# Block two's norms: squares summed on TensorE one block at a time, the table load a stage earlier, the weight split behind the root

### What is the reference?

```python
def second_block(x, ...):                      # x is 512 tokens x 1024
    for layer in range(2):
        h = rmsnorm(x, norm_mix_pre[layer])
        m = attention_mixer(h, ...) if layer % 2 == 0 else recurrent_mixer(h, ...)
        x = x + rmsnorm(m, norm_mix_post[layer])
        h = rmsnorm(x, norm_ffn_pre[layer])
        f = (silu(h @ w_gate) * (h @ w_up)) @ w_down
        x = x + rmsnorm(f, norm_ffn_post[layer])
# rmsnorm(x, g) = x * rsqrt(mean(x*x) + 1e-6) * g, over the 1024 channels
```

### What does the change do?

PE sums the squares of each of the eight channel blocks by itself (`pe_sum`), one after the matmuls of each of blocks 0 to 6, and the last one ahead of the matmuls of block 7; the pairwise adds on DVE go away. The table load of `Ramp.act` and of `post_norm` moves into the `before` part of `squares_beside`, which runs first in every stage that has one. In the ramp, the rounding of weight unit 1 comes behind the first root on ACT, and its remainder behind the first block of x on DVE.

```diff
--- before.py
+++ after.py
@@ -269,6 +269,8 @@
 
             pe.wait_ge(S("w_split"), st["g0"] + 2)
             for k in range(8):
+                if k == 7:
+                    ramp.pe_sum(pe, 7)
                 pe.wait_ge(*ramp.ready(k))
                 for u in range(2):
                     pe.matmul(accs[u], whi[:, u, k, :], rhs[0][:, k, 0:n], start=k == 0, stop=False)
@@ -276,10 +278,9 @@
                     ins = pe.matmul(accs[u], whi[:, u, k, :], rhs[1][:, k, 0:n], start=False, stop=k == 7)
                     if k == 7:
                         ins.then_inc(S("w_used"), 1)
-                if k % 2 and k > 1:
-                    ramp.pe_pair(pe, k // 2 - 1)
+                if k < 7:
+                    ramp.pe_sum(pe, k)
                 yield
-            ramp.pe_pair(pe, 3)
             yield
 
         def pe_stage(pe, st):
@@ -677,7 +678,10 @@
             def zero(v):
                 v.memset(total[:], 0.0)
                 v.drain()
-            return st, total, dict(dve=zero)
+
+            def table(a):
+                a.preload_act_table_set("natural_log_exp_and_others")
+            return st, total, dict(dve=zero, act=table)
 
         def norm_buffers(name):
 
@@ -692,7 +696,6 @@
             summed, rooted, xnew = (Signal(f"post_{n_}", c) for n_, c in (("summed", 1), ("rooted", 1), ("x", NB)))
 
             def act(a):
-                a.preload_act_table_set("natural_log_exp_and_others")
                 a.wait_ge(summed.sem, summed.at(1))
                 inverse_root(a, rstd[:, 0:ntok], root[:, 0:ntok], PW[2][:, 0:ntok], D, epsc[:, 0:1]) \
                     .then_inc(rooted.sem, 1)
@@ -781,10 +784,10 @@
                 self.root1, self.rstd, self.work = spare(0), spare(1), spare(2)
                 self.sq = arena(f"sq_{name}", [P, 4, SEQ], off=57 * K1)
                 self.tmp = arena(f"branch_{name}", [P, 2, SEQ], off=65 * K1)
-                (self.summed1, self.rooted1, self.xnew, self.squared, self.paired, self.summed,
+                (self.summed1, self.rooted1, self.xnew, self.squared, self.summed,
                  self.rounded, self.low, self.rooted) = (Signal(f"ramp_{n_}", c) for n_, c in (
-                     ("total", 1), ("root1", 1), ("x", NB), ("squares", NB), ("pairs", NB // 2),
-                     ("sums", NB // 2), ("rounded", NB), ("low", NB), ("root", 1)))
+                     ("total", 1), ("root1", 1), ("x", NB), ("squares", NB),
+                     ("sums", NB), ("rounded", NB), ("low", NB), ("root", 1)))
 
             def ready(self, k):
                 return self.low.sem, self.low.at(k + 1)
@@ -795,30 +798,30 @@
             def pe(self, e):
                 e.matmul(PW[2][:, 0:SEQ], ones, self.total[:, 0:SEQ], start=True, stop=True).then_inc(self.summed1.sem, 1)
 
-            def pe_pair(self, e, p):
-                e.wait_ge(self.paired.sem, self.paired.at(p + 1))
-                e.matmul(PW[3][:, 0:SEQ], ones, self.sq[:, 2 * p % 4, :], start=p == 0, stop=p == NB // 2 - 1) \
+            def pe_sum(self, e, b):
+                e.wait_ge(self.squared.sem, self.squared.at(b + 1))
+                e.matmul(PW[3][:, 0:SEQ], ones, self.sq[:, b % 4, :], start=b == 0, stop=b == NB - 1) \
                  .then_inc(self.summed.sem, 1)
 
             def act(self, a, st):
-                a.preload_act_table_set("natural_log_exp_and_others")
-                hi_part(a, 0, st, 1, st["body"][1])
                 a.wait_ge(self.summed1.sem, self.summed1.at(1))
                 inverse_root(a, self.root1, self.work, self.halves(PW[2][:, 0:SEQ]), D, epsc[:, 0:1]).then_inc(self.rooted1.sem, 1)
+                hi_part(a, 0, st, 1, st["body"][1])
                 for b in range(NB):
                     a.wait_ge(self.xnew.sem, self.xnew.at(b + 1))
                     a.activation(self.into[0][:, b, 0:SEQ], xT[:, b, 0:SEQ], ACT.Identity, scale=self.gpre(b)) \
                      .then_inc(self.rounded.sem, 1)
-                    if b >= 4 and b % 2 == 0:
-                        a.wait_ge(self.summed.sem, self.summed.at(b // 2 - 1))
+                    if b >= 4:
+                        a.wait_ge(self.summed.sem, self.summed.at(b - 3))
                     a.activation(self.sq[:, b % 4, :], xT[:, b, 0:SEQ], ACT.Square).then_inc(self.squared.sem, 1)
-                a.wait_ge(self.summed.sem, self.summed.at(NB // 2))
+                a.wait_ge(self.summed.sem, self.summed.at(NB))
                 inverse_root(a, self.rstd, self.work, self.halves(PW[3][:, 0:SEQ]), D, epsc[:, 0:1]).then_inc(self.rooted.sem, 1)
 
             def dve(self, v, st):
-                lo_part(v, 0, st, 1, st["body"][1])
                 v.wait_ge(self.rooted1.sem, self.rooted1.at(1))
                 for b in range(NB):
+                    if b == 1:
+                        lo_part(v, 0, st, 1, st["body"][1])
                     v.tensor_tensor(self.halves(self.tmp[:, b % 2, :]), self.halves(self.m[:, b, 0:SEQ]), self.root1, ALU.mult)
                     v.drain()
                     v.scalar_tensor_tensor(out=xT[:, b, 0:SEQ], in0=self.tmp[:, b % 2, :], scalar=self.gpost(b),
@@ -834,11 +837,6 @@
                 v.scalar_tensor_tensor(out=self.into[1][:, b, 0:SEQ], in0=xT[:, b, 0:SEQ], scalar=self.gpre(b),
                                        in1=self.into[0][:, b, 0:SEQ].bitcast(F32), op0=ALU.mult, op1=ALU.subtract) \
                  .then_inc(self.low.sem, 1)
-                if b % 2:
-                    sq = self.sq[:, b % 4, :]
-                    v.wait_ge(self.squared.sem, self.squared.at(b + 1))
-                    v.tensor_tensor(self.sq[:, (b - 1) % 4, :], self.sq[:, (b - 1) % 4, :], sq, ALU.add) \
-                     .then_inc(self.paired.sem, 1)
 
             def scale(self, v, dest, acc):
```

### Where does the old version spend its time?

How to read it: one execution, slowest core, us unless ns; L and a number is a source line. 1 busy time by engine, 2 the same in 40 slices (tenths; PEclk the granted TensorE clock), 3 DMA queues, 4 the chain that set the end, 5 groups by cost and what they waited for, 6 DMA issues and landing times. The chain is left out here.

```text
span 2947.5 us, 47760 instructions
## 1 busy us (share of the span) xinstructions
PE 2524.8 (86%) x19574; PEld 1941.2 (66%) x19574; DVE 1483.9 (50%) x2429; ACT 910.4 (31%) x1468; POOL 207.6 (7%) x347
## 2 busy tenths in 40 slices
PE   5889998958867999886886899879999897799997
PEld 1277667648845766665775566558878665588785
DVE  1045552357664565236675676455542565555523
ACT  0233443211123344321113455332222344422221
POOL 0000000045300000005520000000000000000000
PEclk9989999879978899988998999889999998899998
DMA  9441111100001211110002121123323312233332
GB/s 328 118 75 44 36 31 49 40 2 4 4 22 36 76 39 36 57 40 2 3 4 80 56 60 56 50 60 97 100 85 97 97 57 62 60 94 98 91 97 69
DMA packets 300767, 185.10 MB, mean 63 GB/s; under 512 B 5650, under 2 KB 284708, under 8 KB 300460
## 3 DMA queue, kind: packets, MB, share of 16 engines
q1 hardware_dynamic: 293580, 166.79, 19.0%
q0 software_dynamic: 1808, 5.26, 1.1%
q10 hardware_dynamic: 5200, 10.49, 1.0%
HBM read 177.79 MB, written 4.71 MB: 62 GB/s over the span
## 5 line engine op out<-in xcount | busy, mean ns | idle before, releaser
L244 DVE TENSOR_TENSOR wlo<-wraw,whi 128x1024 fp32r<-128x1024 f32 (+1 forms) x276 | 333.8, 1209 | 499.6 <-ACT whi L237 481.7
L304 PE MATMUL PW<-hhi,whi 128*128 128x512 f32 (+1 forms) x1152 | 434.4, 377 | 64.2 <-DVE hlo L858 39.2
L305 PE MATMUL PW<-hhi,wlo 128*128 128x512 f32 (+1 forms) x1152 | 433.0, 376 | 0.0
L306 PE MATMUL PW<-hlo,whi 128*128 128x512 f32 (+1 forms) x1152 | 432.4, 375 | 0.0
L237 ACT ACTIVATE whi<-wraw 128x1024 fp32r<-128x1024 f32 (+1 forms) x276 | 287.5, 1043 | 292.0 <-PE PW L306 255.0
L304 PEld LDWEIGHTS PW<-hhi,whi 128*128 128x128 f32 x1152 | 220.4, 191 | 106.9 <-issue 53.4
L359 PE MATMUL PW<-hhi,whi 128*128 128x512 f32 (+1 forms) x640 | 242.5, 379 | 23.2 <-DVE hlo L758 18.8
L305 PEld LDWEIGHTS PW<-hhi,wlo 128*128 128x128 f32 x1152 | 220.4, 191 | 38.5
L306 PEld LDWEIGHTS PW<-hlo,whi 128*128 128x128 f32 x1152 | 220.0, 191 | 38.9
L360 PE MATMUL PW<-hhi,wlo 128*128 128x512 f32 (+1 forms) x640 | 226.7, 354 | 0.0
L361 PE MATMUL PW<-hlo,whi 128*128 128x512 f32 (+1 forms) x640 | 226.6, 354 | 0.0
(11 more groups left out here) (399 smaller groups left out, 4440.9 us busy)
## 6 DMA issues: line engine op xcount, KB each, us to landing
wraw<-in_w_in SPq DMA_DIRECT2D x68, 512.0 KB, 3.8
wraw<-in_ffn_w_gate SPq DMA_DIRECT2D x44, 512.0 KB, 3.8
wraw<-in_ffn_w_up SPq DMA_DIRECT2D x44, 512.0 KB, 3.7
wraw<-in_ffn_w_down SPq DMA_DIRECT2D x32, 512.0 KB, 3.7
mod_w<-in_mod_w SPq DMA_DIRECT2D x7, 2048.0 KB, 8.3
wraw<-in_attn_w_in SPq DMA_DIRECT2D x24, 512.0 KB, 3.7
mod_w<-in_mod_w ACTq DMA_DIRECT2D x5, 2048.0 KB, 20.0
wraw<-in_w_out SPq DMA_DIRECT2D x16, 512.0 KB, 3.6
```

The costliest lines, as they stand in the source:

```text
L244: dve.tensor_tensor(wlo[:, slot, 0:kb, :], wraw[:, slot, 0:kb, :], whi[:, slot, 0:kb, :].bitcast(F32), ALU.subtract).then_inc(S("w_split"), 1)
L304: pe.matmul(acc, whi[:, u % 2, k, :], rhi[:, k0 + k, s0:s1], start=a, stop=False)
L305: pe.matmul(acc, wlo[:, u % 2, k, :], rhi[:, k0 + k, s0:s1], start=False, stop=False)
L306: last_mm = pe.matmul(acc, whi[:, u % 2, k, :], rlo[:, k0 + k, s0:s1], start=False, stop=b)
```

### What were the times without the change?

| what | value |
|---|---|
| time, median of 3 runs | 2954.47 us (2953.99 to 2959.49) |
| the profiled execution's own time | 2949.24 us |
| its span in the trace | 2947.5 us |
| mean granted clock of PE | 0.929 of full speed |
| PE busy | 2524.8 us (86%) |
| DVE busy | 1483.9 us (50%) |
| ACT busy | 910.4 us (31%) |
| ACT rounds a weight unit, L237 | 276 times, mean 1043 ns |
| DVE makes its remainder, L244 | 276 times, mean 1209 ns |
| DVE scales a block by the root, L822 | 32 times, median 684 ns |
| ACT table load of the ramp, L804 | 4 times, 1283 ns each |
| ACT table load of `post_norm`, L695 | 2 times, 1283 ns each |

### What was predicted before the run?

The prediction took the change to act where PE stands still, with PE becoming the limit inside the four ramps. Its terms, -2.6 - 0.1 + 2.6, came to about zero: 2954.3 us, range 2949.0 to 2959.5.

### Did it help?

The edit hardly moved the run time (-0.32%).

| | before | after |
|---|---|---|
| median of 20 runs each | 2954.05 us (2951.69 to 2964.48) | 2946.01 us (2939.70 to 2952.49) |
| ratio after / before | | 0.9968, 95% interval 0.9960 to 0.9975 |
| profiled execution, its own time | 2949.24 us | 2950.73 us |
| its span | 2947.5 us | 2948.9 us |

The account below looks back on a forecast made before the run.

Parts of the forecast that it names:

- The start of the ramp: Head of four ramps: root freed 0.3 us (gate/up) or about 1.1 us (mixers); PE's first block no earlier, or 0.7 us later.
- Inside the ramp: Blocks of each ramp: DVE loses some 2.7 us, PE gains 3.8 us and becomes the limit, 2.4 against 2.3 us per block.
- The end of the ramp: Last sum ahead of block 7, root beside 1.5 us of matmuls; estimated net gain 1.3 us per mixer, none at gate/up.
- a danger inside the ramp: Sums at the lower clock for half of each ramp, some 0.9 us more each, nothing won at mixers: 2962 us; slower 0.12.
- The moved table load: Block one's two output stages: PE waits on ACT's rounding, each starts 1.28 us later, 2.6 us lost; other stages hide it.
- The 0.1 us forecast for the last norm: At the last norm, the table load moved earlier was to gain 0.1 us.

### Why was the prediction wrong?

It forecast 2954.3 us, no change that counts, between 2949.0 and 2959.5 us; measured were 2946.01 us against 2954.05 us.

**The main cause.** The four stages in question (two mixers, two gate/up) each begin with a ramp: PE sums the squares of the last norm by a matmul by ones, multiplies eight channel blocks one after the other, and then waits for the next root. In each ramp, the sum over the last squares now runs on PE ahead of the last block's matmuls instead of behind them. What follows it, the root on ACT, the scaling and the split of the next weight unit, then runs partly beside those matmuls, and PE's wait behind the ramp falls from 3.69 to 2.29 us in the mixers and from 5.71 to 4.32 us at gate/up, 5.6 us in all. Two runs isolate it: with only the last sum put back behind block 7 the changed kernel took 2954.4 us, and with only the last two pair sums put ahead of block 7 the kernel before took 2944.7 us against 2953.5 us. That order alone made the four ramps 6.6 us shorter, from the matmul by ones to PE's first matmul behind the wait; in the changed kernel they became 3.65 us shorter, as its other parts took 2.9 us of it back.

**The start of the ramp: as forecast.** It said that the root is freed by 0.3 to 1.1 us, that the weight remainder then stands in DVE's way, and that PE's first block comes no earlier at the mixers and 0.7 us later at gate/up. From the matmul by ones to the first block it was 7.76 us before and 7.99 us after in the first mixer, and 8.06 and 8.72 us in the second gate/up. With the split put back ahead of the root the first block of the first mixer came 1.27 us earlier than in the changed kernel.

**Inside the ramp: PE had no gap, but not for the reason given.** PE was to become the limit, at 2.4 us a block against 2.3 us on DVE. It did run without a gap, but at full clock a block took it 2.25 us (two sums in a row start at 2542.17 and 2544.42 us in the second gate/up ramp) and DVE 2.27 us, so its pace was not the slower one. It fell behind at the start: its first two blocks, the first of them at a granted clock of 0.50, took 3.62 and 3.00 us, and from the third on it ran 1.8 us behind what DVE had ready (all in that ramp of the changed kernel). The six matmuls of a block had been taken as 1.50 us, a stretch that held a start after a wait.

**The end of the ramp and the work behind it: the step that failed.** The root beside block 7 was seen, but with the start and the four more sums set against it the gain was put at 1.3 us in each mixer, an estimate without a working, at nothing at gate/up, and at nothing behind the ramps: 2.6 us in all. The four stages became 3.2, 0.6, 2.6 and 0.6 us shorter, 7.0 us in all. Two terms were wrong. At gate/up the end of the root sets what comes next: it began 0.26 and 0.56 us earlier after the matmul by ones, though PE's own work in the ramp ended later. In the mixers the ramp itself gave 1.6 and 1.2 us, near the forecast. The larger term is the work behind the ramp: put at nothing, it became 3.3 us shorter in all, of which 1.6 us can be told. They came in the first mixer, as PE went on at full clock (19 matmuls in 4 us) where it had been at the lower one (10 in 4 us, granted clock 0.57). The forecast looked for the clock only as a danger inside the ramp, not at what a shorter wait would do to the work behind it.

In the mixers the granted clock over the 4 us behind the ramp was 0.50 to 0.65 in five of six traced ramps after a wait of 3.69 us and 1.00 in eight of eight after 2.29 to 2.31 us; at gate/up, after 4.32 or 5.71 us, it was 0.50 to 0.65 in all fourteen. The Trainium skill, "TensorE: Matmul & The Clock Gate", Part 1, says that the throttled state is the default and activity releases it. The traces agree: in the second gate/up ramp of the changed kernel the clock was 0.50 in PE's first 3.6 us after its wait and 1.00 from 3 us later on, with PE busy all along. In the second mixer the kernel before was one that kept the full clock, and the change's 1.4 us behind that ramp are not shown to come from it: that part took 127.2 us in its trace, and 128.2 to 128.6 us in the kernel before and in the three other kernels with the last sums ahead of block 7.

**The moved table load: right in kind, a little large.** The loss in block one's two `w_out` stages was put at 2.6 us; PE's first matmul came 1.15 and 0.92 us later, 2.1 us. The load took 1.28 us and the next ACT instruction began 1.29 us after the load did; DVE's first remainder, which before had waited for the clearing of `total`, took up the difference. The other four stages that got the load at their head hid it, as far as their spans show; at the last down-projection PE began 0.3 us after the load did and went on. The 0.1 us forecast for the last norm did not show: its root began 1.51 us after the matmul by ones, 1.27 us before. The Trainium skill, "ScalarE: Activation LUTs", section "What ACT_TABLE_LOAD costs", gives the same 1283 ns and a drain of about 1380 ns besides for a switch of sets; here the load's length agrees, and no such drain is seen: in the second gate/up ramp of the kernel before, the load ahead of Silu begins 0.02 us after the instruction in front of it ends, and Silu 0.01 us after the load, so the measurement decides. With the load back in its old place the idle time ahead of the first matmul was 22.60 us again, and the ramps were no slower.

**What stays open.** -7.0 us in the four stages and +2.1 us in the two `w_out` stages make -4.9 us, against -8.0 us by the medians. Taken from the 2954.47 us that the forecast began with, 4.9 us less would be 2949.6 us, just inside its range; the step named above does not explain the 3.1 us beyond that, and they cannot be placed with one trace each: the last down-projection, the same 528 matmuls in every kernel, took from 123.4 to 128.5 us in the seven traces, with the table load at its head or without. The clock may have a part in it. Over their timed runs the four kernels with the last sums ahead of block 7 had a mean granted clock of 0.9290 to 0.9295, the three others 0.9272 to 0.9278, and among 25 runs of the kernel before 0.001 more clock went with some 1.8 us less, an estimate from a line through those runs. That is a correlation and no cause shown. How the parts beside the main cause weigh against each other (single sums, later split, table load) follows from the traces only, since the intervals of those runs overlap with that of the change.

### What carries over to other kernels?

Where a reduction on an engine feeds a serial chain on others, and the same engine has work that does not need the chain, put the reduction first: here moving two sums past one block of matmuls was worth 8.8 us by the medians, 6.6 us of them seen in the four ramps. Judge such a change by when the chain ends, not by when the busy engine ends, and look at what PE does behind a wait that gets shorter. Where two steps stand in line ahead of a third, as the table load and the weight rounding did ahead of the root, moving one of them may be enough. With the load alone out of the ramp, PE's first block came 1.0 to 1.3 us earlier in each; with the split alone moved, or both, it came no earlier, because the weight remainder then stood in DVE's way. The load itself cost 0.9 to 1.15 us in each of two stages whose head has nothing to hide it behind.

### What did the runs show of the hardware that was not expected?

The same dense stretch of matmuls runs at one of two paces at full clock. 100 us out of the last down-projection, of the kernel before and of the kernel after:

```profile
2810.00:2910.00 100.00, 100.00 (x439) 82.04 (x438) 27.66 (x28) 26.52 (x34) 0.00 (x0) 1.00 0.31 91
```

```profile
2810.00:2910.00 100.00, 100.00 (x430) 81.03 (x429) 27.65 (x27) 25.67 (x33) 0.00 (x0) 1.00 0.31 91
```

439 against 430 matmuls with PE never idle and a granted clock of 1.00 in both, 2% apart: from start to start 0.229 us in five of the seven traces and 0.233 us in two. The run with the table load put back had 430 as well, the kernel before with the sums moved 439, so the load at the stage's head does not set the pace; what does was not tried.
